# Hybrid decoder layer on eight cores: weight pieces reordered, projections regrouped two steps ahead, four PSUM banks for the last outputs

**Profile.** How to read it: one execution, slowest core, us unless ns; L and a number is a source line. 1 busy time by engine, 2 the same in 40 slices (tenths; PEclk the granted TensorE clock), 3 DMA queues, 4 the chain that set the end, 5 groups by cost and what they waited for, 6 DMA issues and landing times.

```text
span 586.7 us, 11719 instructions; the slowest of 8 cores (578.9 to 586.7 us)
## 1 busy us (share of the span) xinstructions
PE 514.9 (88%) x3220; PEld 249.4 (43%) x3220; DVE 353.0 (60%) x984; ACT 338.8 (58%) x580; POOL 166.5 (28%) x284
## 2 busy tenths in 40 slices
PE   0664958899999999999999999999999999996663
PEld 0323533345444544454445444544454445442220
DVE  0512532746775687668765786588657865774442
ACT  2312226757776776677667775777677756663110
POOL 6302200222423232323232333233323332323220
PEclk9987868999999999999999999999999999998766
DMA  8999991433544244434443444344444321121221
GB/s 193 209 238 215 201 166 21 109 95 111 130 137 130 104 138 134 126 108 130 135 126 115 127 128 131 120 127 127 127 126 125 93 90 73 58 89 72 73 72 72
DMA packets 53153, 71.88 MB, mean 123 GB/s; under 512 B 30945, under 2 KB 39265, under 8 KB 53090
## 3 DMA queue, kind: packets, MB, share of 16 engines
q1 hardware_dynamic: 43730, 62.22, 34.9%
q0 software_dynamic: 9360, 8.91, 11.2%
HBM read 56.44 MB, written 16.78 MB: 125 GB/s over the span
## 4 chain that ended last, share of the span: by engine, by line
PE 80%; DMA 9%; DVE 4%; issue 3%; ACT 2%; POOL 1%; DVEq 0%; ACTq 0%; POOLq 0%; SPq 0%
PE bk L271 37%; PE bk L431 21%; PE bk L278 8%; DMA sb_wmem_bf<-wmem 8%; PE bk L287 2%; PE bk L364 2%; PE bk L416 1%; PE bk L407 1%; PE bk L376 1%; DVE sb_tO L785 1%; PE bk L353 1%; PE bk L324 1%; PE bk L330 1%; DVE sb_vhat L711 1%; DVE sb_hT L669 1%
## 5 line engine op out<-in xcount | busy, mean ns | idle before, releaser
L271 PE MATMUL bk<-sb_hT,sb_win_bf 128*128 128x512 bf16 x1088 | 258.5, 382 | 4.4 <-DVE sb_hT L669 1.6
L271 PEld LDWEIGHTS bk<-sb_hT,sb_win_bf 128*128 128x128 bf16 x1088 | 100.0, 98 | 112.5 <-issue 12.7
L431 PE MATMUL bk<-sb_wout_bf,sb_yT 128*128 128x512 bf16 x512 | 131.8, 404 | 10.7 <-DVE sb_tO L785 7.4
L785 DVE TENSOR_TENSOR sb_tO<-bk,sb_gpost 128x512 f32<-128x512 f32 x64 | 43.9, 687 | 68.0 <-ACT sb_junk L600 67.9
L431 PEld LDWEIGHTS bk<-sb_wout_bf,sb_yT 128*128 128x128 bf16 x512 | 49.8, 102 | 78.4 <-issue 30.5
L600 ACT ACTIVATE sb_junk<-bk 128x512 bf16<-128x512 f32 x64 | 38.2, 597 | 67.1 <-PE bk L431 67.0
L278 PE MATMUL bk<-sb_win_bf,sb_hT 128*128 128x512 bf16 x256 | 63.0, 391 | 3.4 <-DMA sb_win_bf<-win 3.4
L913 POOL TENSOR_TENSOR sb_yT<-sb_tA,sb_gu 128x512 bf16<-128x512 f32 x32 | 51.2, 1599 | 47.2 <-DVE sb_tA L730 38.0
L510 ACT ACTIVATE sb_xs<-sb_xa 128x1024 bf16<-128x1024 f32 x35 | 36.9, 1056 | 22.9 <-DMA sb_xa<-mem 12.2
L791 DVE SCALAR_TENSOR_TENSOR sb_xd<-sb_tO,sb_r,sb_xd 128x1024 f32<-128x1024 f32 x32 | 41.0, 1281 | 13.3 <-POOL sb_r L926 11.7
L921 POOL TENSOR_SCALAR sb_r<-sb_ss 128x1 f32<-128x1 f32 x32 | 10.0, 313 | 131.3 <-ACT sb_junk L600 131.3
(11 more groups left out here) (85 smaller groups left out, 606.0 us busy)
## 6 DMA issues: line engine op xcount, KB each, us to landing
sb_xd<-x SPq DMA_DIRECT2D x32, 512.0 KB, 3.3
out<-sb_xd SPq DMA_DIRECT2D x32, 512.0 KB, 2.8
sb_xa<-x SPq DMA_DIRECT2D x31, 512.0 KB, 4.1
sb_win_bf<-win POOLq DMA_DIRECT2D x4, 1024.0 KB, 57.3
sb_xa<-mem SPq DMA_DIRECT2D x4, 512.0 KB, 15.8
sb_wout_bf<-wout POOLq DMA_DIRECT2D x2, 1024.0 KB, 38.4
sb_win_bf<-win POOLq DMA_DIRECT2D x1, 1280.0 KB, 20.6
sb_wmem_bf<-wmem POOLq DMA_DIRECT2D x1, 1024.0 KB, 47.7
```

The costliest lines, as they stand in the source:

```text
L271: r = q.matmul(out=o[:], lhsT=win_bf[:, k, col:col + P], rhs=hT[s % 2][:, k, :], start=(k == 0), stop=(k == 7))
L431: r = q.matmul(out=bk[B_D][:], lhsT=yT[n % 3][:, k, :], rhs=wout_bf[:, k, half * 512:(half + 1) * 512], start=(k == 0), stop=(k == 7))
L785: q.tensor_tensor(out=tO[:, hs], in0=bk[B_D][:], in1=gpost[:, hs], op=ALU.mult).then_inc(v_o, 1)
```

**Starting point.**

- time before, median of 3 (lowest to highest): 588.61 us (586.79 to 588.71)
- the profiled execution's own time: 588.27 us
- span of its slowest core (all cores 578.9 to 586.7): 586.7 us
- TensorE busy in matmuls: 514.9 us, 88% of the span
- VectorE, ScalarE, GpSimd busy: 353.0, 338.8, 166.5 us
- TensorE busy, 0 to 120 us: 73.1 us
- TensorE busy, 120 to 520 us: 399.1 us
- TensorE busy, 520 to 587 us: 42.7 us
- TensorE's granted clock, mean of the core: 0.948
- moved by DMA: 71.88 MB

**Reference program.**

```python
h = rms_norm(x, pre_norm_g)
proj = h @ w_in                                   # 1024 -> 2816
a_u, a_v, sq, sk, sv, mq, z = jnp.split(proj, split_at, axis=-1)

# A: 4 groups x 128 channels, chunks of 128 rows; v is normalised per group
y_a = chunked_spatial_gating(gelu(a_u), gelu(a_v), v_norm_g, v_norm_b, w_spatial, b_spatial)
#     = u * (tril(w_s) @ vhat + b_s)
# B: window of 128, 4 query heads, 2 kv heads x 64, sinks and a relative bias
y_b = sliding_window_attention(sq, sk, sv, attn_sinks, rel_bias)
# C: 4 heads x 64 against 256 memory tokens
mk, mv = jnp.split(rms_norm(mem, mem_norm_g) @ w_mem_kv, 2, axis=-1)
y_c = memory_cross_attention(mq, mk, mv)

y = jnp.concatenate([y_a, y_b, y_c], axis=-1) * silu(z)
x = x + rms_norm(y @ w_out, post_norm_g)
```

**Patch.** The prologue now transposes eight tiles of x instead of six, and the memory after them, and does 28 projection groups: all 22 of super-tile 0, in an order that follows the pieces of the weights, and six of super-tile 1. The first piece is split in two; the memory weights move behind five of the other pieces and the output weights stay last. The loop starts at step -1 and works two steps further ahead on projections and transposes (tile `k + 10`); the last six steps with groups have 4, 4, 4, 4, 3 and 3. From tile 28 on the output halves rotate over four PSUM banks, the three of the projections and the old one. Besides, x has four input buffers instead of three, the squares go to a scratch tile, `ybc` has one buffer instead of two, and the spatial bias is made by two matmuls and four VectorE operations in place of eight matmuls. Lines that only follow the new numbering are left out below.

```diff
+G_STEP_LAST = (0, 4, 8, 12, 16, 19, 22)
 G_MQ, G_Q, G_K, G_SV = 0, 2, 5, 7
 G_V = (4, 6, 11, 12)
 G_U = (8, 9, 10, 13)
 G_Z = (18, 19, 20, 21, 14, 15, 16, 17)
-T_DMA = 6
-
-PIECES = [(512, 1152), (2176, 2688), (2688, 2816), (0, 512), (1664, 2176), (1152, 1664)]
+
+PRO = ([(0, j) for j in (0, 1, 2, 3, 5) + G_U] + [(1, j) for j in (0, 1, 2, 3, 5)] + [(0, j) for j in G_V]
+       + [(0, j) for j in (7, 14, 15, 16, 17, 18, 19, 20, 21)] + [(1, 4)])
+LAST = 27
+
+PIECES = [(896, 1152), (512, 896), (0, 512), (2176, 2688), (2688, 2816), (1664, 2176), (1152, 1664)]
+FIRST = (0, 2, 8, 4, 7, 14, 18)
+T_DMA = 8
+
+
+def pos(s, j):
+
+    return PRO.index((s, j)) if (s, j) in PRO else s * GPS + j
+
+
+def step_groups(k):
+
+    if k < 4 * NS - 10:
+        s, part = divmod(k + 6, 4)
+        return [(s, j) for j in range(G_STEP[part], G_STEP[part + 1])]
+    part = k - (4 * NS - 10)
+    return [(NS - 1, j) for j in range(G_STEP_LAST[part], G_STEP_LAST[part + 1])]
+
+
+def step_tile(k):
+
+    return k + 10 if k + 10 < NT else None
 
 
...
+    def xa_tile(ja):
+
+
+        if 4 <= ja < 8:
+            return xa[ja % 4], d_xw[ja % 4], 16
+        return xa[ja % 4], d_xa[ja % 4], 16 * (ja // 4 + (1 if ja < 4 else 0))
+
+    def load_xa(q, ja, src):
+
+        if ja >= 4:
+            q.wait_ge(v_xs, ja - 3)
+        tile, done, _ = xa_tile(ja)
+        q.dma_start(out=tile[:], in_=src).then_inc(done, 16)
+
+    def load_x(q, n):
+        load_xa(q, seq_x(n), x_d[n * P:(n + 1) * P, :])
...
+    def out_bank(n, half):
+
+        return bk[B_D] if n <= LAST else bk[(B_PJ, B_PJ + 1, B_PJ + 2, B_D)[(2 * (n - LAST - 1) + half) % 4]]
...
+        load_x(q, 0)
+        for n in range(1, 4):
+            load_x(q, n)
+        for i in range(4):
+            load_xa(q, 8 + i, mem_d[i * P:(i + 1) * P, :])
+        q.dma_start(out=bsrow, in_=bsrow_d).then_inc(d_bsrow, 16)
+        q.dma_start(out=vbcol[:], in_=vbcol_d).then_inc(d_vbcol, 16)
+        q.dma_start(out=EBT[:], in_=ebias_d).then_inc(d_ebias, 16)
+        q.dma_start(out=esink[:], in_=sinks_d).then_inc(d_sinks, 16)
+        load_x(q, 8)
+        q.dma_start(out=vgcol[:], in_=vgcol_d).then_inc(d_vgcol, 16)
+        load_x(q, 9)
+        transpose_x(8)
+        for k in range(-1, NT + 1):
+            if k >= 1:
+                store(k - 1)
+            n = step_tile(k)
+            if n is not None and n + 1 < NT:
+                load_x(q, n + 1)
+            if k + 1 < NT:
+                load_residual(k + 1)
+            if k == 0:
+                q.dma_start(out=gpost[:], in_=gpost_d).then_inc(d_gpost, 16)
+            if n is not None:
+                transpose_x(n)
...
-            if n or half:
-                q.wait_ge(v_o, 2 * n + half)
+            i = 2 * n + half
+            if n <= LAST:
+                if i:
+                    q.wait_ge(v_o, i)
+                else:
+                    q.wait_ge(v_bias, 1)
+            elif i < 2 * (LAST + 1) + 3:
+                q.wait_ge(a_pj, NS * GPS)
             else:
-                q.wait_ge(v_bias, 1)
+                q.wait_ge(v_o, i - 3)
+            o = out_bank(n, half)
             for k in range(8):
-                r = q.matmul(out=bk[B_D][:], lhsT=yT[n % 3][:, k, :], rhs=wout_bf[:, k, half * 512:(half + 1) * 512],
+                r = q.matmul(out=o[:], lhsT=yT[n % 3][:, k, :], rhs=wout_bf[:, k, half * 512:(half + 1) * 512],
                              start=(k == 0), stop=(k == 7))
             r.then_inc(p_out, 1)
 
+        def spatial_bias():
+
+            q.wait_ge(v_wsm, 1)
+            q.wait_ge(g_ones, 1)
+            q.wait_ge(d_bsrow, 16)
+            q.wait_ge(v_hT, 12)
+            q.matmul(out=bk[B_D][:], lhsT=ones_f, rhs=wsm, start=True, stop=True)
+            q.matmul(out=bk[B_S1][:], lhsT=ones_f[0:1, :], rhs=bsrow, start=True, stop=True).then_inc(p_bias, 1)
+
         q.wait_ge(v_ident, 1)
-        transposes(0, B_S0)
-        transposes(1, B_S1)
-        q.wait_ge(v_hT, 1)
-        transposes(2, B_S0)
-        q.wait_ge(v_hT, 2)
-        transposes(3, B_S1)
-        for j in range(G_STEP[0], G_STEP[1]):
+        for ja in range(4):
+            transposes(ja)
+        for j in (0, 1, 2, 3, 5):
             project(0, j)
-        transposes(4, B_S0)
-        transposes(5, B_S1)
+        project(0, G_U[0])
+        project(0, G_U[1])
+        transposes(4)
+        project(0, G_U[2])
+        transposes(5)
+        project(0, G_U[3])
+        transposes(6)
+        transposes(7)
+        for j in (0, 1, 2, 3, 5):
+            project(1, j)
+        for j in G_V:
+            project(0, j)
+        project(0, G_SV)
+        project(0, G_Z[4])
+        project(0, G_Z[5])
+        transposes(8)
+        transposes(9)
+        project(0, G_Z[6])
+        transposes(10)
+        project(0, G_Z[7])
+        transposes(11)
         mem_kv(0)
-        transposes(6, B_S0)
-        transposes(7, B_S1)
         mem_kv(1)
-        for j in range(G_STEP[1], G_STEP[2]):
-            project(0, j)
-        transposes(8, B_S0)
-        transposes(9, B_S1)
-        q.wait_ge(v_wsm, 1)
-        q.wait_ge(g_ones, 1)
-        for g in range(4):
-            gs = slice(g * P, (g + 1) * P)
-            q.matmul(out=bk[B_D][:, gs], lhsT=vbb_t[:, gs], rhs=wsm[:, gs], start=True, stop=False)
-            r = q.matmul(out=bk[B_D][:, gs], lhsT=ones_row, rhs=bsrow[0:1, gs], start=False, stop=True)
-        r.then_inc(p_bias, 1)
-        for step in range(-2, NT):
-            s, part = (step + 4) // 4, step % 4
-            j, has_b = G_STEP[part], step + 4 < NT
-            n, has_n = step + 1, 0 <= step + 1 < NT
-            if step + 2 < NT:
-                window_logits(step + 2)
-            if has_b:
-                project(s, j)
+        project(0, G_Z[0])
+        project(0, G_Z[1])
+        window_logits(0)
+        project(0, G_Z[2])
+        mem_logits(0, 0)
+        project(0, G_Z[3])
+        mem_logits(0, 1)
+        spatial_bias()
+        project(1, G_V[0])
+        for k in range(-1, LAST + 1):
+            g, n = step_groups(k), k + 1
+            window_logits(k + 2)
+            project(*g[0])
+            spatial(n)
+            if k < 0:
+                mem_logits(0, 2)
+            project(*g[1])
+            if k < 0:
+                mem_logits(0, 3)
+            elif k % 4:
+                mem_logits(k // 4 + 1, k % 4)
+            if k >= 0:
+                out_project(k, 0)
+            window_values(n)
+            project(*g[2])
+            mem_values(n)
+            if len(g) > 3:
+                project(*g[3])
+            if k >= 0 and k % 4 == 0:
+                mem_logits(k // 4 + 1, 0)
+            y_transposes(n)
+            if len(g) > 4:
+                project(*g[4])
+            if k >= 0:
+                out_project(k, 1)
+            if len(g) > 5:
+                project(*g[5])
+        window_logits(30)
+        for k in range(LAST + 1, NT):
+            n, has_n = k + 1, k + 1 < NT
             if has_n:
                 spatial(n)
-            if has_b:
-                project(s, j + 1)
-            if has_b and part:
-                if s:
-                    mem_logits(s, part)
-                else:
-                    mem_logits(0, 2 * part - 4)
-                    mem_logits(0, 2 * part - 3)
-            if step >= 0:
-                out_project(step, 0)
+            if k == LAST + 1:
+                window_logits(31)
+            out_project(k, 0)
             if has_n:
                 window_values(n)
-            if has_b:
-                project(s, j + 2)
+            out_project(k, 1)
             if has_n:
                 mem_values(n)
-            if has_b:
-                project(s, j + 3)
-                if part == 0:
-                    mem_logits(s, 0)
-            if has_n:
                 y_transposes(n)
-            if has_b:
-                project(s, j + 4)
-            if step >= 0:
-                out_project(step, 1)
-            if has_b and part in (0, 3):
-                project(s, j + 5)
 
...
+        def square(ja, outs=0):
+
+            tile, done, count = xa_tile(ja)
+            q.wait_ge(done, count)
+            if ja >= 4:
+                q.wait_ge(g_ra, ja - 3)
+
+            if ja:
+                q.wait_ge(a_sq, ja)
+            if outs:
+                q.wait_ge(a_sq2, outs)
+            q.activation(out=junk[:], in_=tile[:], func=AF.Square, accum_out=ssA[ja % 4][:]).then_inc(a_sq, 1)
...
+        normalise(0)
+        normalise(1)
+        hT_out(0)
+        normalise(2)
+        hT_out(1)
+        normalise(3)
+        hT_out(2)
+        hT_out(3)
+        normalise(4)
+        normalise(5)
+        hT_out(4)
+        normalise(6)
+        hT_out(5)
+        normalise(7)
+        hT_out(6)
+        hT_out(7)
+        stats(2)
+        stats(3)
+        vhat_out(2)
+        vhat_out(3)
+        q.wait_ge(d_gmem, 16)
+        normalise(8)
+        normalise(9)
+        hT_out(8)
+        normalise(10)
```

(330 more changed lines are left out.)

231 lines of the change are left out of this document (62 added, 169 removed).

**After the run.** Faster: a run takes 3.8% less time than it did.

The changed kernel takes 565.62 us (median of 4, 564.91 to 566.39) against 588.66 us before: the ratio is 0.9616, interval [0.9593, 0.9639], 23 us faster. That is about half of the forecast gain of 44.6 us, and 5.6 us above the stated range. The profiled execution took 566.39 us.

The account below looks back on a forecast made before the run. TensorE was taken as never stopping in the middle, with losses at both ends, the head bound by weight transfers: 588.6 - 33 (head) - 12 (tail) + 3 = 546.6, put at 544 us for a better head; range 531 to 560.

Parts of the forecast that it names:

- The head: Kernel start: loop's first step ends at about 104 us with 33 groups done, against 22 at 118; 33 us saved.
- The landing: Prologue: the last projection piece lands at about 80 us, TensorE having done 23 groups meanwhile.
- The five groups and the rest: Prologue after the last piece: five groups at 1.73 us, logits and bias bring the loop's first step to about 92.
- The loop: Middle of the kernel: TensorE never stops, so only groups done earlier win there, 11 x 1.73 = 19 us.
- The 3 us: Thinner last steps of the loop: VectorE may come late there, giving 3 us back.
- The tail: Four tiles without projections: with four banks, output halves follow each other; 11.5 us a tile falls to 8.5, 12 us in all.
- a better head: Kernel start: loads waiting for a buffer leave the queue to the weights, moving the forecast from 546.6 to 544 us.
- The feared way to the other side: Loop: new step order leaves TensorE waiting each step; 29 steps of 2 us, 58 us, about 602 us; slower 0.03.

**Why the prediction was only half right.**

**What made the kernel faster.** TensorE no longer stands still for weights at the start, and the output halves at the end no longer wait for one bank. With the weight pieces alone put back in the old order the kernel took 589.7 us, all of the 23 us gone: TensorE then waited 23.2 us in one piece for the u columns (the weights that make the gating's input u), which it otherwise had in time. This does not price the order apart from the regrouping, as the new order of the groups is made for the new order of the pieces, nor apart from the four tiles of x that now stand among the weights in their queue. With the one bank and the old order of the tail put back the kernel took 578.2 us, so the tail is worth 12.5 us. Against these gains, 14 of the 19 us of projections that were taken out of the loop came back there as longer steps. The smaller parts of the change (input buffers, scratch tile, spatial bias) were not tried alone.

**The head: right in kind, 11 us too good.** The forecast was that the last projection piece lands at about 80 us with 23 groups done, that the loop's first step starts at 92 and ends at 104. The landing held: the last piece was issued at 40.66 us and took 36.9, so it was there by 77.6, and 23 groups were done by 77.4. But then TensorE had another job that was left out of the count, the memory's keys and values, 7.0 us (77.40 to 84.42), which put it 4.4 us behind the 80. The five groups and the rest took 13.9 us instead of 12, so the step started at 98.3: 1.9 us more. That step took 16.7 us instead of 12, 4.7 us more: 2.73 us were a wait for ScalarE's exponentials, and the granted clock was 0.91 between 100 and 120 us. So it ended at 115.0. Treating the prologue as bound by transfers was wrong at its end: TensorE waited 0.2 us for weights, and its own chain of work, which begins at 20.4 us when the first four tiles are ready, set the time.

**The loop: the step that failed.** The forecast held that TensorE never stops in the middle, so that the 11 groups done early come off the loop in full, 19 us, and took 3 us back for the thin last steps. Measured, the loop of 28 steps became 5.0 us shorter: 14 us came back. The 3 us were right: the last two steps, with three groups each, took 11.99 and 11.93 us, where by their groups they should take some 10.5 (13.94 us for a step of five, less two of 1.73), and 2.0 us of that is a wait for VectorE's attention output `sb_ybc`. The other 11 us were put at nothing. The reason for most of them is on ScalarE, which the forecast left out of the loop since TensorE was busy all the time before. Moving the projections two steps ahead and leaving the memory logits where they were put the first pair of memory exponentials of a super-tile (four tiles of 128 rows) between two SiLU evictions (ScalarE emptying projection banks with SiLU), with two more function-table loads of 1.28 us just before the window logits need their bank. With the memory exponentials replaced by squares, which need no other table, the kernel took 557.6 us: 8.1 us came back, TensorE's 4.9 us of waits for exponentials in the loop were gone, and the 28 steps, from the first logits on, took 401.0 us (115.27 to 516.30) instead of 409.2 (114.68 to 523.86). So the table loads are more than half of the 14 us. Beside them and the last two steps the trace shows waits for VectorE's scaling of an output half, 0.4 us in every fourth step, 2.7 us in the loop against 0.9 before; these were not tested, and the last 1 us or so is not placed.

**The tail: right, with help from the clock.** The forecast was 11.5 us a tile falling to 8.5, 12 us in all. It became 8.3 us a tile, and the stretch after the last group 13.9 us shorter. The forecast saw that the matmuls ran at half speed there, but did not say what the clock would give back. The windows of the tail, before, before on another core, after, and with the one bank put back (start:end, us, busy time of PE, PEld, DVE, ACT, POOL, granted clock, DMA share, GB/s):

```profile
532.00:587.00 55.00, 30.72 (x144) 11.80 (x140) 22.75 (x49) 9.45 (x22) 12.00 (x18) 0.69 0.21 77
```

```profile
529.98:578.90 48.92, 23.41 (x142) 10.48 (x144) 22.82 (x50) 9.44 (x22) 12.16 (x18) 0.85 0.24 87
```

```profile
524.00:565.00 41.00, 23.19 (x144) 10.88 (x140) 23.29 (x48) 9.75 (x23) 10.98 (x19) 0.84 0.28 103
```

```profile
525.60:577.40 51.80, 26.98 (x145) 11.61 (x144) 23.57 (x48) 9.76 (x23) 10.05 (x19) 0.78 0.21 82
```

As many recorded matmuls, 144, kept TensorE busy for 30.7 us before and for 23.2 after, with the granted clock at the higher of its two levels, 2.4 GHz, for more of the stretch (0.84 against 0.69): 7.5 us of the tail's 13.9 are matmuls that run faster, not waits that are gone. The shorter gaps are not all of this. Core 4 of the kernel before ran the old tail at 0.85 and took 48.9 us for it, 6 us less than the slowest core with the same program. Over the eight cores the clock of this stretch was 0.67 to 0.85 before, 0.84 to 0.93 after, and 0.70 to 0.84 with the one bank put back. So the change raised it on the whole, but a part of the gain is that the slowest core before had a low one; at a like clock (0.85 and 0.84) the tail fell from 48.9 to 41.0 us.

**The sum.** Forecast: 33 us at the head (14 for an earlier start and 19 for the groups), 12 at the tail, 3 given back, and some 2.6 more for a better head, 44.6 in all. Measured: 2.9 and 19.0 at the head, 13.9 at the tail, 14.0 given back by the loop, 21.8 us of span. The two mis-sized terms, 11 us each, are the head and the loop. The feared way to the other side, a wait of 2 us in each step, came in part: not in each step but as 1.7 us in every four full steps and 1.5 us in each of the last two, 0.5 us a step on average.

**What to carry to other kernels.**

When work is shifted against the rest of a software pipeline, list for every engine which neighbours each operation gets, and not only the count on the engine that is busy all the time: on ScalarE a new neighbour with another function table cost two loads of 1.28 us a time and 8 us in the end. Work taken out of a full loop comes off its time only as long as no other engine's chain inside a step becomes the longer one. At the start, order the loads by the order of use and then count all of the engine's own jobs up to the border, the small ones too; the last load's landing is a lower bound, not the time. And look at a thin stretch on all cores before pricing it: the slowest core can be the one with the lowest clock there.

**What the runs showed of the hardware.**

- Square ran without a table load between SiLU and SiLU and after the GELU, and the copies did so between exponentials; after the kernel's first activation, a Square with a load before it, only Exp, SiLU and GELU made ScalarE load. A switch cost 1.31 us from the end of one activation to the start of the next, of which 1.28 is the load.
- With the old order of pieces TensorE stood still for 23.2 us, its granted clock was 0.58 between 40 and 60 us, and the two groups behind the gap took 5.46 us; two groups at the higher level, 2.4 GHz, took 3.45.
- The same tail ran at a granted clock of 0.85 on one core and 0.69 on another of the same execution, and took 48.9 and 54.9 us.
